# The causal mask of the second block's attention as an identity matmul on TensorE, with other pairs of row blocks

### Which function is being tuned?

```python
def fox_attention(q, k, v, log_f):
    ...
        s = jnp.einsum('bhqd,bhkd->bhqk', qi, k, preferred_element_type=jnp.float32) * scale
        s = s + ci[..., :, None] - c[..., None, :]
        s = jnp.where(kpos[None, :] <= qpos[:, None], s, -jnp.inf)
        p = jax.nn.softmax(s, axis=-1)
        return jnp.einsum('bhqk,bhkd->bhqd', p.astype(v.dtype), v)
...
def nsa_attention(q, kc, vc, ks, vs, kw, vw):
    ...
        valid_s = kpos <= qpos[None, None, :, None]
        s = jnp.einsum('bgrqd,bgqkd->bgrqk', qi, kg, preferred_element_type=jnp.float32) * scale
        p_s = jax.nn.softmax(jnp.where(valid_s[:, :, None], s, -jnp.inf), axis=-1)
        ...
        p_w = jax.nn.softmax(jnp.where(valid_w, s, -jnp.inf), axis=-1)
    ...
    o_n = g[..., 0:1] * o_c + g[..., 1:2] * o_s + g[..., 2:3] * o_w
```

### Which lines change?

For decay and gated units the causal mask is no longer added by VectorE. A bf16 matmul of the identity with a 128 x 128 mask tile adds it to the last 128 columns of the scores in PSUM: for a decay unit between the decay-term matmul and the scores, for the four units of a gated group after the scores of all four. The row minimum is then a plain reduction. The mask constant shrinks from 512 to 128 columns. The gated groups pair row blocks (0, 1) and (2, 3) instead of (0, 3) and (1, 2). The rotary operations of VectorE come later inside one turn of the input stage's loop.

```diff
--- before.py
+++ after.py
@@ -169,8 +169,8 @@
         Q += (NPAR * 4 + 31) // 32 * 32
         fc = at("fc", [5 * P + S + 32], f32, Q)
         Q += (5 * P + S + 32) * 4
-        bc = at("bc", [5 * P + 4 * 248 + 8 * P], bf16, Q)
-        Q += (5 * P + 4 * 248 + 8 * P) * 2
+        bc = at("bc", [2 * P + 4 * 248 + 8 * P], bf16, Q)
+        Q += (2 * P + 4 * 248 + 8 * P) * 2
         neg_g = at("neg_g", [2], f32, Q)
         zero = at("zero", [1], f32, Q + 32 + 1024 + 512)
         cols = at("cols", [4, 64], f32, Q + 32)
@@ -181,9 +181,9 @@
         ident, rot, headmean, mean1024, mean256 = (fc[:, i * P:(i + 1) * P] for i in range(5))
         tri = fc[:, 5 * P:5 * P + S]
         valid0 = fc[:, 5 * P + S:5 * P + S + NCMP]
-        identb, causal = bc[:, 0:P], bc[:, P:5 * P]
-        cmask = bc[:, 5 * P:5 * P + 4 * 248].rearrange("p (t n) -> p t n", t=4)
-        headsel = bc[:, 5 * P + 4 * 248:].rearrange("p (h n) -> p h n", h=8)
+        identb, causal = bc[:, 0:P], bc[:, P:2 * P]
+        cmask = bc[:, 2 * P:2 * P + 4 * 248].rearrange("p (t n) -> p t n", t=4)
+        headsel = bc[:, 2 * P + 4 * 248:].rearrange("p (h n) -> p h n", h=8)
 
         def pcol(name, i=0, n=1):
             a = PAR[name][0] + i
@@ -315,7 +315,7 @@
         U1 = ([("b1", 2 * p + r, t) for p in range(4) for t in range(TT) for r in range(2)]
               + [("mem", 2 * p + r, t) for p in range(2) for t in range(TT) for r in range(2)])
         UF = [("fox", 2 * p + r, t) for p in range(4) for t in T_ORDER for r in range(2)]
-        UN = [(k, p + 4 * r, t) for p in range(4) for both in ((0, 3), (1, 2)) for k in ("sel", "win")
+        UN = [(k, p + 4 * r, t) for p in range(4) for both in (T_ORDER[0::2], T_ORDER[1::2]) for k in ("sel", "win")
               for t in both for r in range(2)]
         units, FIRST = list(U1), {"b1": 0}
         for l in range(LAYERS):
@@ -363,8 +363,7 @@
         def group_output(u):
 
             _, h, t = units[u][:3]
-            t2 = units[u + 2][2]
-            return [y[:, h % 4, :].rearrange("p (t n) -> p t n", n=P)[:, t:t2 + 1:t2 - t, :] for y in (yn_hi, yn_lo)]
+            return [y[:, h % 4, t * P:(t + 2) * P] for y in (yn_hi, yn_lo)]
 
         def outputs_before(u):
 
@@ -567,6 +566,7 @@
                         pe.wait_ge(row_min if units[u - 4][0] == "b1" else row_exp, u - 3)
                     if kind == "fox":
                         nc.tensor.matmul(s_bank(u)[:, 0:w], headsel[0:96, h, :], c3[0:96, 0:w], start=True, stop=False)
+                        nc.tensor.matmul(s_bank(u)[:, t * P:w], identb, causal, start=False, stop=False)
                 for u in (i, i + 1):
                     _, h, t = units[u][:3]
                     r = slice(HD * (u - i), HD * (u - i) + HD)
@@ -579,8 +579,9 @@
                     else:
                         q_ = qb[r, h % 4, t * P:(t + 1) * P]
                         k_ = ksw[r, 0 if kind == "sel" else 1, 0:w]
-                    mm = nc.tensor.matmul(s_bank(u)[:, 0:w], q_, k_, start=kind != "fox", stop=True)
-                    mm.then_inc(scored, 1)
+                    mm = nc.tensor.matmul(s_bank(u)[:, 0:w], q_, k_, start=kind != "fox", stop=kind not in GATED)
+                    if kind not in GATED:
+                        mm.then_inc(scored, 1)
 
             def turn(j, u0):
 
@@ -617,11 +618,10 @@
             def group_values(j):
 
                 kind, h, t = units[j][:3]
-                t2 = units[j + 2][2]
                 pe.wait_ge(p_kept, j + 4)
                 if kind == "sel":
                     pe.wait_ge(o_lo, outputs_before(j))
-                for c in range(t2 + 1):
+                for c in range(t + 2):
                     for r in range(2):
                         v_ = vsw[:, 0 if kind == "sel" else 1, c, r * HD:(r + 1) * HD]
                         rows = slice(HD * r, HD * r + HD)
@@ -634,8 +634,15 @@
                 if kind == "win":
                     for r in range(2):
                         mm = nc.tensor.matmul(ps[6][HD * r:HD * r + HD, 0:2 * P], vbd[:, r, (h % 4) * HD:(h % 4 + 1) * HD],
-                                              cprobT[:, t:t2 + 1:t2 - t, r * P:(r + 1) * P], start=False, stop=True)
+                                              cprobT[:, t:t + 2, r * P:(r + 1) * P], start=False, stop=True)
                     mm.then_inc(pv_done, 1)
+
+            def causal_ends(i, n):
+
+                for u in range(i, i + n):
+                    t = units[u][2]
+                    nc.tensor.matmul(s_bank(u)[:, t * P:width(u)], identb, causal, start=False,
+                                     stop=True).then_inc(scored, 1)
 
             def attend(u0, u1, freed, un=None, gate_tiles=(), mix=()):
 
@@ -645,6 +652,8 @@
                         if units[i] == ("mem", 0, 0):
                             pe.wait_ge(qk_final, len(QK))
                         scores(i, u0, freed)
+                    if gated_:
+                        causal_ends(i, 2)
                     if u0 <= i - 4 < u1:
                         turn(i - 4, u0)
                     if i - 6 >= u0:
@@ -668,6 +677,7 @@
                     if g < 16:
                         scores(j + 4, u0, freed)
                         scores(j + 6, u0, freed)
+                        causal_ends(j + 4, 4)
                     turn(j + 2, u0)
                     if g == 1:
                         pe.wait_ge(cmp_kept, 2 * (LIN_OF[u0] + 1))
@@ -1319,11 +1329,8 @@
                     if kind == "b1":
                         V.tensor_tensor_reduce(out=srow[:, u % 4, :], in0=s_bank(u)[:, :], in1=lnc[:, t, :], scale=1.0,
                                                scalar=3e38, op0=ALU.add, op1=ALU.min, accum_out=mn).then_inc(row_min, 1)
-                    elif kind == "mem":
+                    else:
                         V.tensor_reduce(mn, s_bank(u)[:, 0:w], AX.X, ALU.min).then_inc(row_min, 1)
-                    else:
-                        V.tensor_tensor_reduce(out=s_bank(u)[:, 0:w], in0=s_bank(u)[:, 0:w], in1=causal[:, S - w:S], scale=1.0,
-                                               scalar=3e38, op0=ALU.add, op1=ALU.min, accum_out=mn).then_inc(row_min, 1)
 
             def scale_rows(j):
 
@@ -1565,22 +1572,6 @@
                               cs2[:, :, CMP_LEN - 1:CMP_LEN - 1 + CMP_STEP * (NCMP - 1) + 1:CMP_STEP]).then_inc(csc_kept, 1)
                 dve.wait_ge(rs_kept, 3 + 2 * l)
                 for i in range(len(jobs) + 2):
-                    if 0 <= i - 2 < len(jobs) and tiles[jobs[i - 2]][0] in ("qr", "kr"):
-                        t = jobs[i - 2]
-                        kind, idx, _, _, bank = tiles[t][:5]
-                        dve.wait_ge(fg_parts, l + 1)
-                        dve.wait_ge(trig_scaled, 2 * (l + 1))
-                        dve.wait_ge(roped, roped_n - len(ROPE))
-                        dve.wait_ge(rotated, roped_n + 1)
-                        V.scalar_tensor_tensor(out=t1[:, :], in0=ps[bank][:, :], scalar=-0.125 if kind == "qr" else 1.0,
-                                               in1=cs2[:, 0, :], op0=ALU.mult, op1=ALU.mult).then_inc(dve_took, 1)
-                        link(V.tensor_tensor(ps[5][:, :], ps[5][:, :], cs2[:, 1, :], ALU.mult))
-                        dve.wait_ge(*took(t))
-                        if kind == "qr":
-                            V.tensor_tensor(qb[:, idx, :], ps[5][:, :], t1[:, :], ALU.add).then_inc(roped, 1)
-                        else:
-                            V.tensor_tensor(ksw[:, idx, :], ps[5][:, :], t1[:, :], ALU.add).then_inc(roped, 1)
-                        roped_n += 1
                     if i < len(jobs) and jobs[i] in SCALED:
                         scale(jobs[i])
                     if i == 26:
@@ -1646,6 +1637,22 @@
                         V.tensor_copy(c3[32:40, :], mid_b[0:8, :])
                         link(V.tensor_tensor(t1[0:8, :], rt[0:8, :], mid_b[0:8, :], ALU.subtract))
                         V.tensor_copy(c3[64:72, :], t1[0:8, :]).then_inc(fg_parts, 1)
+                    if 0 <= i - 2 < len(jobs) and tiles[jobs[i - 2]][0] in ("qr", "kr"):
+                        t = jobs[i - 2]
+                        kind, idx, _, _, bank = tiles[t][:5]
+                        dve.wait_ge(fg_parts, l + 1)
+                        dve.wait_ge(trig_scaled, 2 * (l + 1))
+                        dve.wait_ge(roped, roped_n - len(ROPE))
+                        dve.wait_ge(rotated, roped_n + 1)
+                        V.scalar_tensor_tensor(out=t1[:, :], in0=ps[bank][:, :], scalar=-0.125 if kind == "qr" else 1.0,
+                                               in1=cs2[:, 0, :], op0=ALU.mult, op1=ALU.mult).then_inc(dve_took, 1)
+                        link(V.tensor_tensor(ps[5][:, :], ps[5][:, :], cs2[:, 1, :], ALU.mult))
+                        dve.wait_ge(*took(t))
+                        if kind == "qr":
+                            V.tensor_tensor(qb[:, idx, :], ps[5][:, :], t1[:, :], ALU.add).then_inc(roped, 1)
```

(5 more changed lines are left out.)

### What does the profiler show before the change?

One profiled execution on the slowest core, in us unless ns is written; L12 is line 12 of the kernel. 1 busy time (PEld: TensorE's weight loads), 2 busy tenths in 40 slices (PEclk: granted clock), 3 DMA queues, 4 the chain that ended last, 5 costly groups with the idle time before them and its releaser, 6 DMA issues.

```text
span 2266.2 us, 30314 instructions
## 1 busy us (share of the span) xinstructions
PE 2219.6 (98%) x11200; PEld 1768.4 (78%) x11200; DVE 1142.8 (50%) x1960; ACT 609.7 (27%) x1440; POOL 1495.0 (66%) x679
## 2 busy tenths in 40 slices
PE   8999999999999989999999999999999999999998
PEld 6876888888877857778888888878667788888886
DVE  7868567773343175557540243442665566411422
ACT  5248222221020155541220121111455512200210
POOL 7650787778866604449887888755334487878884
PEclk9999999999999999999999999999999999999998
DMA  5320233333323301113233233323211122333231
GB/s 194 105 75 2 75 102 93 98 98 102 104 87 107 121 20 47 57 51 98 93 96 100 93 103 93 102 88 110 65 38 49 55 91 86 103 94 101 93 100 67
DMA packets 54922, 195.81 MB, mean 86 GB/s; under 512 B 7312, under 2 KB 7312, under 8 KB 54544
## 3 DMA queue, kind: packets, MB, share of 16 engines
q1 hardware_dynamic: 52496, 187.85, 26.3%
q10 hardware_dynamic: 2304, 6.22, 0.7%
HBM read 191.82 MB, written 2.10 MB: 86 GB/s over the span
## 4 chain that ended last, share of the span: by engine, by line
PE 88%; DVE 6%; issue 2%; DMA 1%; POOL 1%; ACT 1%; DVEq 0%; SPq 0%; POOLq 0%
PE bank L479 25%; PE bank L481 25%; PE bank L480 25%; PE bank L582 3%; PE bank L592 3%; PE bank L613 2%; PE bank L629 1%; DMA w_raw<-wstream 1%; PE bank L555 1%; DVE tmp L1677 1%; PE bank L495 1%; DVE bank L1325 1%; PE bank L516 1%; PE bank L632 1%; DVE prow L1336 1%
## 5 line engine op out<-in xcount | busy, mean ns | idle before, releaser
L424 POOL TENSOR_TENSOR w_hi<-w_raw,zero 128x1024 fp32r<-128x1024 f32 x336 | 650.8, 1937 | 717.6 <-PE bank L481 646.0
L427 POOL TENSOR_TENSOR w_lo<-w_raw,w_hi 128x1024 fp32r<-128x1024 f32 x336 | 845.6, 2517 | 26.4
L479 PE MATMUL bank<-hn_hi,w_hi 128*128 128x512 f32 x1632 | 653.8, 401 | 13.4 <-POOL w_lo L427 12.6
L481 PE MATMUL bank<-hn_hi,w_lo 128*128 128x512 f32 x1632 | 638.5, 391 | 0.0
L480 PE MATMUL bank<-hn_lo,w_hi 128*128 128x512 f32 x1632 | 637.9, 391 | 0.0
L479 PEld LDWEIGHTS bank<-hn_hi,w_hi 128*128 128x128 f32 x1632 | 307.8, 189 | 87.9 <-issue 14.4
L481 PEld LDWEIGHTS bank<-hn_hi,w_lo 128*128 128x128 f32 x1632 | 307.8, 189 | 66.3
L480 PEld LDWEIGHTS bank<-hn_lo,w_hi 128*128 128x128 f32 x1632 | 308.2, 189 | 62.3 <-issue 2.2
L479 PE MATMUL bank<-hid_hi,w_hi 128*128 128x512 f32 x688 | 267.6, 389 | 0.0
L480 PE MATMUL bank<-hid_lo,w_hi 128*128 128x512 f32 x688 | 267.6, 389 | 0.0
L481 PE MATMUL bank<-hid_hi,w_lo 128*128 128x512 f32 x688 | 267.6, 389 | 0.0
(11 more groups left out here) (285 smaller groups left out, 2676.6 us busy)
## 6 DMA issues: line engine op xcount, KB each, us to landing
w_raw<-wstream SPq DMA_DIRECT2D x352, 512.0 KB, 3.5
x<-xT SPq DMA_DIRECT2D x4, 512.0 KB, 7.6
out<-yout ACTq DMA_DIRECT2D x8, 256.0 KB, 2.2
mem_x<-memT SPq DMA_DIRECT2D x1, 1024.0 KB, 12.2
lnc<-lncount ACTq DMA_DIRECT2D x1, 1024.0 KB, 5.8
cs<-trig ACTq DMA_DIRECT2D x2, 512.0 KB, 3.4
par<-params ACTq DMA_DIRECT2D x1, 696.0 KB, 5.6
bc<-bconst ACTq DMA_DIRECT2D x1, 664.0 KB, 7.0
```

The lines of the kernel that those rows point to most:

```text
L424: nc.gpsimd.tensor_tensor(w_hi[:, slot, :], w_raw[:, slot, :], zeros, ALU.add).then_inc(w_rounded, 1)
L427: nc.gpsimd.tensor_tensor(w_lo[:, slot, :], w_raw[:, slot, :], w_hi[:, slot, :].bitcast(f32), ALU.subtract).then_inc(w_split, 1)
L479: nc.tensor.matmul(ps[bank][:, 0:cols_], wh, a_h, start=c == 0, stop=False)
L481: mm = nc.tensor.matmul(ps[bank][:, 0:cols_], wl, a_h, start=False, stop=c == chunks - 1)
```

### How fast was the old version?

| | |
|---|---|
| median of 3 runs | 2268.7 us (2267.97 to 2269.96) |
| profiled execution: time, span | 2267.97 us, 2266.2 us |
| granted TensorE clock | 0.995 |
| TensorE matmul, busy | 2219.6 us (98%) |
| VectorE, busy | 1142.8 us (50%) |
| ScalarE, busy | 609.7 us (27%) |
| GpSimd, busy | 1495.0 us (66%) |
| chain that ended last, share of TensorE | 88% |

### Did it help?

The edit cost 0.77% of the run time.

The kernel with the change takes 2285.1 us in the median of 4 runs (2284.12 to 2285.53), against 2269.05 us before: a ratio of 1.0077 (95% interval 1.0064 to 1.0088), 16 us slower. All 35 timings of it on record lie between 2282.7 and 2291.3 us (median 2286.1).

A forecast was written before the change was run, and what follows sets the result against it. TensorE was taken to pace the gated part, with both engines near their limit in the decay part; 11.3 + 2.8 - 0.4 - 2.5 gave about +11 us, cut to +9 for hidden matmul cost: 2277.7 us, range 2269 to 2288.

The forecast's parts named there:

- the rotary code: Input stage: VectorE's rotary operations move within a stretch that TensorE paces, so they count nothing.
- The gated masks: Gated part: 128 mask matmuls on TensorE at an estimated 88 ns add 11.3 us, nearly all on the path.
- The decay masks: Decay part: 64 mask matmuls on TensorE add 5.6 us, of which half is counted, 2.8 us in the sum.
- a stretch of 30 us: Decay-attention part: TensorE idles 2.4 us of 30 and VectorE is busy for 24.6, both near their limit.
- VectorE would gain little: Plain minimum 415 ns against a masked median of 512; 2 to 3 us back, in the decay part alone.
- The pairs: Gated part: 64 narrow value matmuls become 32 wide ones, the rest drop: -0.4 us; gate projection expected to cover uneven groups.

### Why the range held while the main cause was missed

**The main cause was not in the sum.** The change made the kernel 16 us slower (2269.05 to 2285.11 us), and about 10 of them come from a reordering in VectorE's code that has nothing to do with the mask. The prediction said that the rotary code moves within a stretch that TensorE paces, counted nothing for it and named no rival for it. That step failed. With the rotary operations put back and the rest of the change kept, the kernel took 2275.2 us; with nothing but their move it took 2277.1 us, 8.5 us more than before. What TensorE paces can still be held up, when the operation that moves is one that TensorE waits for. In the loop of the input stage the rotary operations of one tile now stand behind the scaling of a later tile, and the scaling waits for that tile's last matmul. The rotary operations need nothing of that later tile. So they could no longer run under its matmuls, and TensorE, whose next instruction needed their bank, idled for 2.8 us in each of the two layers. By the Trainium skill's page "PSUM — Partial Sum Buffer", section "Engine vs sequencer instructions", matmuls start in program order; the trace agrees, since the small multiplications behind the held rotation, whose input ScalarE had written at 716.4 us, started only after it, at 732.9 us.

**The wait cost more than its length.** After the idle 2.8 us the granted clock was at 0.50 of full speed, for some 6 us of work in the first layer (to 737.1 us) and some 3 us in the second, and matmuls that start some 0.22 us apart at full clock started 0.43 us apart. The input stages grew by 6.2 and 4.5 us. With 12 unused matmuls put into each wait the clock stayed at 1.00 and the stages grew by 3.2 to 3.3 us each: the kernel did more work and took 2280.6 instead of 2285.1 us. Of the 10.7 us of both layers 6.5 are the wait and 4.2 the low clock behind it. Why the low clock lasted twice as long in one layer as in the other stays open.

**The gated masks: right in kind, sized at double.** The prediction took 128 gated mask matmuls at 88 ns each, 11.3 us, scaled by columns from a longer bf16 matmul. With only the mask moved, the gated part grew from 158.7 to 161.5 us in the first layer and to 161.6 in the second: 2.8 us for 64, 44 ns each, 5.7 us in all. The share of busy time of a group was the wrong price. The records give the new matmuls 222 ns each from start to modelled end and 102 ns each of busy time (13.1 us for 128), but the busy time of all matmuls of the gated part grew by only 3.15 us for 64, 49 ns each (157.88 to 161.03 us): the rest of the 102 ns had been counted for their neighbours before. Four of them in a row start 60 ns apart, which is nearer to what they added.

**The decay masks: little net, as forecast.** The prediction took 2.8 us for them and gave 2.5 us back. At the same granted clock the first layer's decay part went from 51.9 to 52.2 us: 1.8 us more busy time on TensorE, 1.5 us less idle time. Over all traces and both layers its length goes with the clock. Where that was 1.00, it took 51.0 us without these masks and 50.9 to 51.0 us with them; where it was 0.97, 51.8 to 52.1 us without and 52.2 to 52.8 us with them. So the masks cost between nothing and some 0.6 us per layer. The forecast took the idle time of this part from a stretch of 30 us, 2.4 us of it; over the whole part it was 5.7 us of 51.9, so there was more room than it counted. Where TensorE waits for VectorE some of the time, added matmuls fall partly into the waits. That VectorE would gain little was also right: its busy time fell from 1142.8 to 1137.7 us, and its plain minima took nearly as long as the masked ones had.

**The pairs: nothing, as forecast.** The prediction gave them -0.4 us. It also spoke of dropping the rest of the narrow value matmuls, where 128 of their 256 instructions stay; its -0.4 us was worked out with the right counts. With the new pairs the gated part got 0.3 to 0.4 us shorter per layer and the projections behind it 0.4 to 0.5 us longer, and the totals with the new and the old pairs were 2275.2 and 2274.6 us.

**The sum.** Forecast were 11.3 + 2.8 - 0.4 - 2.5 us, cut to 9 us. The stages show about 10.7 (rotary) + 5.7 (gated masks) + 0.8 (decay at the same granted clock, 0.3 and 0.5 us), with the pairs at zero: 17.2 us, against 16.1 between the medians and 17.7 between the two profiled spans. That the time of 2285.1 us fell into the range of 2269 to 2288 us was luck: a term that was too large stood in for one that was missing. Without the rotary move the same forecast of 2277.7 us would have been 2.5 us too high. One part stays open: in three other places the granted clock fell in some traces and not in others. Ahead of the decay part that was worth some 2.5 us and in it some 1 us; the third lies ahead of the first input stage, where it was 0.57 to 0.67 between 640 and 644 us in four of the six traces and 1.00 in the other two, one of them that of the whole change. What decides it was not isolated, and it limits what can be read from totals to about 2 us.

### What carries over to other kernels?

When a block of code moves inside an engine's loop, list for each of its operations what now stands ahead of it on that engine and what that waits for, and then who waits for the moved operation; "same stage, engine not the bottleneck" doesn't answer this. Price an added matmul by the growth of a stretch (44 ns here), or if there is none yet by the start-to-start distance of its kind (60 ns here), not by its share of busy time (102 ns), and set it against the idle time of that stretch. A wait of the matmul engine of a few microseconds costs more than its length where the clock falls behind it, and the granted clock of the stretch right behind the wait shows how much.

### What was not expected of the hardware?

- An idle stretch of 2.8 us of TensorE was followed by half the granted clock until 737.1 us, some 6 us after the work resumed at 731.0 us. In the second layer the same idle 2.8 us was followed by full clock for nearly 2 us of work and then by some 3 us at half. Twelve matmuls of no use in its place kept the clock at 1.00, and the input stage of the first layer was 2.9 us shorter for them.
- A 128-column bf16 matmul of the identity, with its weight load, lengthened a stretch that TensorE fills by 44 ns (2.8 us for 64).
- Moving the masked add off VectorE freed next to nothing of it: its 192 fused adds with minimum were busy for 90.0 us, the 192 plain minima in their place for 82.4 us (88.4 us for 208, less 6.0 us for the 16 of the memory attention, which were there before), and its whole busy time fell by 5.1 us.
